# Weight units from 34 on in two transfers of 64 partitions, with at most five in flight

## The chip, the cores and the metric

The kernel runs on 8 cores of one Trainium2 chip. All eight run the same program; each computes 64 of the 512 output positions and reads all weights for itself. The metric is the device time in microseconds of the slowest core. Three runs of the kernel before gave 246.14, 242.32 and 246.31 us (median 246.14).

## The reference

The reference is one layer of a streaming encoder in float32, with width 1024, on 16 learned tokens followed by 512 frames:

```
xn = rmsnorm(h, norm1_g);  proj = xn @ w_in          # q, k, v, u, two gates
attn = stick_breaking_attention(q, k, v)             # 4 heads of 64, strictly causal
y    = s5_ssm(u, ...)                                # 32 groups, 64 complex states each
ssm  = gelu(y) * sigmoid(gelu(y) @ w_glu + b_glu)
mixed = sigmoid(gate_a) * (attn @ w_attn_proj) + sigmoid(gate_s) * (ssm @ w_ssm_proj)
h = h + mixed @ w_o
up = causal_dwconv(rmsnorm(h, norm2_g) @ w_up, conv_w, conv_b)   # 1024 -> 2 * 2816, width 3
h = h + (silu(up_gate) * up_val) @ w_down                        # 2816 -> 1024
```

What matters here is the last part. `w_up` and `w_down` are large, each is used once, and a core multiplies them with only 66 or 64 columns of activations.

## The kernel before, in words

**The weight stream.** `w_u` and `w_kv` are loaded first, on their own. All other weights come as a stream of 100 units, `w_stream`, each of 128 partitions by 1024 float32, that is 512 KB with a row of 4 KB in each partition. Units 0 to 33 are for q, the gates, the attention projection, the GLU, the SSM projection and `w_o`. Units 34 to 99 are the feed-forward part: two up units (a gate tile and a value tile) for each of 22 tiles, and one down unit for each, which follows its pair two tiles later (`ffn_order`).

**Slots.** The units lie in 37 slots of SBUF. `slot_table` gives each unit its slot, the unit that was in it before (`BEFORE`) and how often the slot has been filled (`TURN`). Some slots open late, when the tensors that share their memory are done: at unit 34 (after the attention scores), at 36 (after the attention values) and at 42 (after the SSM states were read).

**The order of issue.** SyncE (SP) issues all units in one loop (lines 345 to 383 of the kernel), in order, on one queue. Ahead of a unit it can wait for four things: the stage gates just named, the slot's last user (`used`, a count that TensorE raises at the end of each unit), and, from unit 24 on, the landing of an earlier unit (line 382). That last wait bounds how many units are in flight: four up to unit 70, three from unit 71 on. Each slot has a semaphore `raw_in`, which a landed transfer raises by 16.

**The users.** TensorE takes the units in the order of the stream. `weights(unit)` (line 1072 on) waits for the slot's semaphore. `tile_unit` (matmuls at line 1082) multiplies an up unit as 16 matmuls of 64 output rows each, twice for each of 8 blocks of rows; `slab_unit` (line 1092) does the units of the projections; `down` (line 1300) adds two matmuls of 512 columns into one bank. VectorE and ScalarE do the convolution and the product for each tile behind that. At the end VectorE and ScalarE copy the two halves of the result, and SP stores them in two transfers of 64 partitions each (line 386).

**What precedes the feed-forward part.** Until the SSM states are read, TensorE's own work and the waits between engines set the time. Unit 42 is the first unit that waits for the end of that stage.

Of the kernel before, what the change touches and what calls it, by code (L numbers as in the profile page):

```python
# [66 lines left out]
PARTS = [slice(COLS * i, COLS * (i + 1)) for i in range(P // COLS)]  # L67
# [19 lines left out]
U_Q, U_ATT, U_GLU, U_SSM, U_WO, U_UP = 0, 11, 20, 22, 26, 34  # L87
# [4 lines left out]
def ffn_order():  # L92

    pairs, downs, at = [], [], U_UP
    for f in range(KF + LAG):
        if f < KF:
            pairs.append(at)
            at += 2
        if f >= LAG:
            downs.append(at)  # L100
            at += 1
    return pairs, downs, at


UP_AT, DOWN_AT, UNITS = ffn_order()
EARLY, U_SLOTS, K_SLOTS, V_SLOTS = 7, 8, 4, 5
FIRST = EARLY + U_SLOTS + K_SLOTS + V_SLOTS
U_TURN = EARLY + 4
FLIGHT, FLIGHT_UP = 4, 3
AT_SCORES, AT_VALUES, AT_STATES = 34, 36, 42  # L110
OPENED = {AT_SCORES: 2, AT_VALUES: 3, AT_STATES: 8}
SLOTS = FIRST + sum(OPENED.values())


def slot_table():

    slot, before, turn, new, oldest = [], [], [], 0, 0
    fresh = [i < FIRST or any(a <= i < a + n for a, n in OPENED.items()) for i in range(UNITS)]
    for i in range(UNITS):
        if fresh[i]:  # L120
            slot.append(new)
            before.append(None)
            turn.append(0)
            new += 1
        else:
            slot.append(slot[oldest])
            before.append(oldest)
            turn.append(turn[oldest] + 1)
            oldest += 1
    return slot, before, turn  # L130


SLOT, BEFORE, TURN = slot_table()
HALF_OUT = KD // 2
GATES = 4
GATE_BANKS = (5, 6, 2, 3)
# [6 lines left out]
def build_program():  # L143
# [5 lines left out]
    stream_d = nc.dram_tensor("w_stream", (UNITS, P, UW), F32, kind="ExternalInput").ap()  # L149
# [10 lines left out]
    with ctx:  # L160
# [6 lines left out]
        def sem(name):  # L167
            return ctx.enter_context(nc.semaphore(name))

        def over(*groups):  # L170

            made, size = {}, 0
            for group in groups:
                st = ExitStack()
                for name, shape, *dt in group:
                    made[name] = alloc(st, name, shape, *dt)
                st.close()
                size = max(size, sum(-(-int(np.prod(shape[1:])) // 16) * 16 for _, shape, *_ in group))
            sb("under_" + groups[0][0][0], [P, size])
            return made  # L180
# [80 lines left out]
        raw = [at[f"raw{i}"] for i in range(SLOTS)]  # L261
# [7 lines left out]
        raw_in = [sem(f"raw_in{i}") for i in range(SLOTS)]  # L269
# [36 lines left out]
        def tiles_of(bank, first, count):  # L306

            return ps[:, bank, first * TW:(first + count) * TW].rearrange("p (m q) -> p m q", q=TW)[:, :, 0:W]
# [27 lines left out]
        @block.sync  # L336
        def _(sp):
            for k in range(KD):
                sp.dma_start(xraw[:, k, 1, :], x_in_d[k]).then_inc(x_in[k], 16)
                sp.dma_start(wur[:, k, :], wu_d[k]).then_inc(wu_in[k], 16)  # L340
            for i in range(2):
                sp.dma_start(kvr[i][:], wkv_d[i]).then_inc(kv_in[i], 16)
            sp.dma_start(xres[:], xwin_d).then_inc(xres_in, 16)
            for i in range(UNITS):
                if i == EARLY:

                    sp.wait_ge(u_ps, KS)
                if i == U_TURN:

                    sp.wait_ge(u_set, KS)  # L350
                    sp.dma_start(u_dram, u_s[:].rearrange("p j r c -> p j (r c)")).then_inc(u_out, 16)
                    sp.wait_ge(u_out, 16)
                    for j in range(T8):
                        p0 = GH * (T8 - 1 - j)
                        sp.dma_start(uc[p0:p0 + GH].rearrange("h g r c -> h g (r c)"),
                                     u_dram[:, j, :].rearrange("(g h) n -> h g n", h=GH)).then_inc(u_in, 16)

                if i == EARLY + U_SLOTS:

                    sp.wait_ge(k_ps, 2)  # L360
                if i == EARLY + U_SLOTS + K_SLOTS:

                    sp.wait_ge(v_ps, KT)
                    sp.dma_start(bt[:], bt_d).then_inc(bt_in, 16)
                    sp.dma_start(craw[:], c_d).then_inc(c_in, 16)
                if i == AT_SCORES:

                    sp.wait_ge(z_ps, 1)
                if i == AT_VALUES:

                    sp.wait_ge(av_ps, 1)
                if i == AT_STATES:

                    sp.wait_ge(st_read, KS)
                    sp.wait_ge(bu_ps, KS)
                if BEFORE[i] is not None:

                    sp.wait_ge(used, BEFORE[i] + 1)
                if i >= FIRST:

                    ahead = i - (FLIGHT if i < U_UP + SLOTS else FLIGHT_UP)
                    sp.wait_ge(raw_in[SLOT[ahead]], 16 * (TURN[ahead] + 1))
                sp.dma_start(raw[SLOT[i]][:], stream_d[i]).then_inc(raw_in[SLOT[i]], 16)
            for b in range(2):
                sp.wait_ge(y_set[b], 1)
                sp.dma_start(out_d[PARTS[b]], y_sb[PARTS[b]]).then_inc(out_done, 16)
            sp.wait_ge(out_done, 32)
# [112 lines left out]
        def _(act):  # L500
# [164 lines left out]
            for b in range(2):  # L665
                mine = slice(b * HALF_OUT, (b + 1) * HALF_OUT)
                act.wait_ge(h2_set, b + 1)
# [26 lines left out]
        def _(dve):  # L694
# [230 lines left out]
            for b in range(2):  # L925
                mine = slice(b * HALF_OUT, (b + 1) * HALF_OUT)
                ins = dve.tensor_tensor(gated[:, 0, mine], tiles_of(b, 0, HALF_OUT), gates[:, mine, :], ALU.mult)
            ins.then_inc(a_read, 1)
# [7 lines left out]
            for b in range(2):  # L936
                if b == 0:
                    dve.wait_ge(ssm_half, 1)
                else:
                    dve.wait_ge(used, U_SSM + KS)  # L940
                mine = slice(b * HALF_OUT, (b + 1) * HALF_OUT)
                link(dve.tensor_tensor(gated[:, 1, mine], tiles_of(SSM_BANK + b, 0, HALF_OUT),
                                       gates[:, KD + b * HALF_OUT:KD + (b + 1) * HALF_OUT, :], ALU.mult))
                dve.tensor_tensor(mixed[:, mine], gated[:, 0, mine], gated[:, 1, mine], ALU.add).then_inc(mix_set, 1)
# [51 lines left out]
        def _(pe):  # L996
# [12 lines left out]
            def whole(k, part):  # L1009
                return [x2[:, k, part, c0:c1] for _, c0, c1 in halves]  # L1010
# [58 lines left out]

            def weights(unit):  # L1070

                pe.wait_ge(raw_in[SLOT[unit]], 16 * (TURN[unit] + 1))
                return raw[SLOT[unit]][:]

            def tile_unit(unit, out, x, x_set=None):

                w_ = weights(unit).rearrange("p (k c) -> p k c", c=P)
                for k in range(KD):
                    if x_set and k % HALF_OUT == 0:
                        pe.wait_ge(x_set, k // HALF_OUT + 1)  # L1080
                    for part in PARTS:
                        ins = pe.matmul(out[part], w_[:, k, part], x[:, k, :], start=k == 0, stop=k == KD - 1)  # L1082
                ins.then_inc(used, 1)

            def slab_unit(unit, banks, xs, out_cols, first, last, half_done=None):

                w_ = weights(unit).rearrange("p (k c) -> p k c", c=out_cols)
                for k, x_ in enumerate(xs):
                    for m_ in range(out_cols // P):
                        bank, i = divmod(m_, HALF_OUT)  # L1090
                        for part in PARTS:
                            ins = pe.matmul(ps[part, banks + bank, i * TW:i * TW + W],  # L1092
                                            w_[:, k, m_ * P + part.start:m_ * P + part.stop], x_,
                                            start=first and k == 0 and i == 0, stop=last and k == len(xs) - 1,
                                            skip_group_check=True)
                        if half_done and last and m_ == HALF_OUT - 1:
                            ins.then_inc(half_done, 1)
                ins.then_inc(used, 1)
# [117 lines left out]
            for kt in range(KT - 1):  # L1216
                ins = pe.matmul(ps[:, kt, 0:HW], negones[:], aw[:, 4, :] if kt == 3 else later[:, kt],
                                start=False, stop=True, skip_group_check=True)
# [193 lines left out]
```

## Time and profile before

| | before |
|---|---|
| median of 3 runs | 246.14 us (242.32 to 246.31) |
| profiled execution, its own time | 242.1 us |
| its span, slowest core (core 0) | 240.5 us |
| spans of all cores | 235.2 to 240.5 us |
| TensorE busy, share of the span | 202.1 us, 84% |
| VectorE, ScalarE, GpSimd busy | 59%, 42%, 34% |
| moved by DMA | 63.35 MB, mean 263 GB/s |
| chain that ended last, by engine | DMA 47%, PE 27%, DVE 9%, issue 8%, ACT 7% |

PE is TensorE's matmul side, PEld its weight loads, DVE VectorE, ACT ScalarE, POOL GpSimd, SP SyncE; a name with a q is that engine's sequencer. Times in the trace are counted from the start of the span. "Issue" is time in which the engine waited for nothing that the profile shows. A transfer's time to landing runs from its issue on SP to its last semaphore update.

### The profile page before, as it was taken

The numbers are of one execution on the slowest core, as the hardware profiler recorded it, in microseconds if no ns is written. First come the engines' busy times: TensorE is split into PE (matmuls) and PEld (weight loads), VectorE is DVE, ScalarE is ACT, GpSimd is POOL, SyncE is SP. The second block draws the span as 40 slices with busy tenths as digits, with TensorE's granted clock in tenths as the row PEclk, the third lists the DMA queues.
The fourth block names the chain that finished last, engine by engine and source line by source line (L and its number), as shares of the span: only waits on it lengthen the run. The fifth ranks groups of instructions, "written<-read, shape, count | busy, mean of one in ns | idle before, by whom it ended". The sixth has DMA issues, their size and how long they took to land.

```text
span 240.5 us, 8622 instructions; the slowest of 8 cores (235.2 to 240.5 us)
## 1 busy us (share of the span) xinstructions
PE 202.1 (84%) x3384; PEld 175.2 (73%) x3384; DVE 142.9 (59%) x324; ACT 99.9 (42%) x220; POOL 82.9 (34%) x98
## 2 busy tenths in 40 slices
PE   6868999999989753899899899486999999977583
PEld 6757999999889752788686478476888877765330
DVE  0598986997399981898989320246255544534221
ACT  2793849269849027631313400164234333323110
POOL 1265277889898878426460000000000000000000
PEclk9795999999999997699999999997999999999967
DMA  6999994969996999996928999999988888989841
GB/s 145 251 326 320 302 347 164 245 266 157 280 315 200 279 283 345 314 307 156 279 100 217 326 314 318 322 322 333 311 274 307 260 258 275 286 268 282 279 161 44
DMA packets 19495, 63.35 MB, mean 263 GB/s; under 512 B 2304, under 2 KB 3456, under 8 KB 19200
## 3 DMA queue, kind: packets, MB, share of 16 engines
q1 hardware_dynamic: 18880, 62.02, 83.4%
q10 hardware_dynamic: 576, 0.79, 1.3%
q8 instruction: 27, 0.44, 0.8%
q14 instruction: 12, 0.10, 0.2%
HBM read 61.59 MB, written 1.21 MB: 261 GB/s over the span
## 4 chain that ended last, share of the span: by engine, by line
DMA 47%; PE 27%; DVE 9%; issue 8%; ACT 7%; SPq 1%; DVEq 0%; ACTq 0%
DMA raw<-w_stream 44%; PE ps L1082 6%; PE ps L1020 5%; DMA wur<-w_u 3%; PE ps L1144 2%; PE ps L1066 2%; PE ps L1178 2%; PE ps L1300 2%; DVE u_s L798 2%; PE ps L1053 1%; PE ps L1227 1%; PE ps L1184 1%; PE ps L1213 1%; DVE sinw L757 1%; DVE sm L723 1%
## 5 line engine op out<-in xcount | busy, mean ns | idle before, releaser
L1082 PEld LDWEIGHTS ps<-z,raw 128*64 128x64 f32 x1408 | 48.8, 138 | 20.6 <-issue 19.3
L1082 PE MATMUL ps<-z,raw 128*64 128x66 f32 x1408 | 49.2, 223 | 10.8 <-issue 5.8
L683 ACT ACTIVATE cv<-ut,cols 128x64 f32<-128x64 f32 x44 | 17.0, 433 | 32.5 <-DVE ut L977 32.3
L1300 PE MATMUL ps<-raw,act 128*64 128x512 f32 x88 | 27.5, 664 | 1.0 <-DMA raw<-w_stream 0.9
L1020 PE MATMUL ps<-x,wuh 128*128 128x264 f32 (+1 forms) x128 | 22.3, 318 | 5.0 <-DVE x L710 3.4
L986 DVE SCALAR_TENSOR_TENSOR cv<-ut,cols,cv 128x64 f32<-128x64 f32 x88 | 21.2, 281 | 6.2 <-ACT cv L683 5.1
L1020 PEld LDWEIGHTS ps<-x,wuh 128*128 128x128 f32 x128 | 19.8, 219 | 6.0 <-issue 6.0
L977 DVE TENSOR_TENSOR ut<-ps,nv 128x132 f32<-128x132 f32 x22 | 6.5, 295 | 26.5 <-PE ps L1082 26.3
L1082 PE MATMUL ps<-xw,raw 128*64 128x66 f32 x576 | 19.1, 223 | 2.9 <-issue 2.9
L1082 PEld LDWEIGHTS ps<-xw,raw 128*64 128x64 f32 x576 | 17.8, 137 | 4.5 <-issue 4.4
L1144 PE MATMUL ps<-vh,x 128*128 128x256 f32 x80 | 15.4, 285 | 0.0
L1144 PEld LDWEIGHTS ps<-vh,x 128*128 128x128 f32 x80 | 12.6, 188 | 0.1
L710 DVE SCALAR_TENSOR_TENSOR x<-xraw,cols,x 128x530 fp32r<-128x530 f32 x8 | 10.1, 1264 | 3.6 <-ACT sq L521 2.6
L419 POOL TENSOR_TENSOR acc<-acc,sq 128x530 f32<-128x530 f32 x6 | 8.9, 1484 | 9.1 <-ACT sq L521 8.8
L1020 PE MATMUL ps<-x,wul 128*128 128x264 f32 x64 | 12.0, 316 | 0.1
L401 POOL TENSOR_TENSOR g_tmp<-pw,braw 128x512 f32<-128x512 f32 x8 | 11.5, 1437 | 1.1
L401 POOL TENSOR_TENSOR g_in<-g_in,g_tmp 128x512 f32<-128x512 f32 x8 | 11.4, 1431 | 1.1
L687 ACT ACTIVATE cv<-cv 128x64 f32<-128x64 f32 x22 | 5.6, 256 | 14.9 <-DVE cv L986 14.9
L1144 PE MATMUL ps<-vl,x 128*128 128x256 f32 x40 | 11.2, 281 | 0.0
L1006 PE MATMUL ps<-x,kh 128*128 128x264 f32 x64 | 10.6, 288 | 0.0
L1092 PEld LDWEIGHTS ps<-mixed,raw 128*64 128x64 f32 x256 | 7.8, 137 | 3.8 <-issue 3.8
L1092 PE MATMUL ps<-mixed,raw 128*64 128x66 f32 x256 | 8.3, 223 | 2.7 <-issue 2.6
(226 smaller groups left out, 389.1 us busy)
## 6 DMA issues: line engine op xcount, KB each, us to landing
raw<-w_stream SPq DMA_DIRECT2D x100, 512.0 KB, 6.7
xraw<-x_seq SPq DMA_DIRECT2D x8, 265.0 KB, 8.6
wur<-w_u SPq DMA_DIRECT2D x8, 256.0 KB, 9.1
kr<-w_kv SPq DMA_DIRECT2D x1, 1024.0 KB, 14.4
vr<-w_kv SPq DMA_DIRECT2D x1, 1024.0 KB, 16.8
u_turn<-u_s SPq DMA_DIRECT2D x1, 928.0 KB, 7.7
uc<-u_turn SPq DMA_DIRECT2D x8, 116.0 KB, 4.0
bt<-scan_bt SPq DMA_DIRECT2D x1, 512.0 KB, 5.1
```

The costliest lines, as they stand in the source:

```text
L401: link(pool.tensor_tensor(o, a, b, op))
L419: pool.tensor_tensor(acc[:], acc[:], sq[k % 2][:], ALU.add).then_inc(acc_set, 1)
L683: act.activation(cv[f % 2][:, part], ut[f % 2][:, part, 0:OWN], ACT.Identity, bias=cols[:, C_CB + t:C_CB + t + 1], scale=cols[:, C_CW + t: ...
L710: dve.scalar_tensor_tensor(x2[:, k, 1, :], xraw[:, k, 1, :], cols[:, C_G1 + k:C_G1 + k + 1], x2[:, k, 0, :].bitcast(F32), ALU.mult, ALU.su ...
L977: dve.tensor_tensor(ut[f % 2][:], up_bank(f)[:, 0:2 * TW].rearrange("p (m q) -> p m q", q=TW)[:, :, 0:W], rate2, ALU.mult).then_inc(ut_set, 1)
L986: dve.scalar_tensor_tensor(cv[f % 2][:, part], ut[f % 2][:, part, tap:tap + OWN], cols[:, t:t + 1], cv[f % 2][:, part], ALU.mult, ALU.add)\
L1006: ins = pe.matmul(o, w_, x_, start=start and i == 0, stop=stop and i == 2)
L1020: ins[m_] = pe.matmul(ps[:, 2 * m_ + half, 0:c1 - c0], w_[:, k, m_ * P:(m_ + 1) * P], x_, start=k == 0 and i == 0, stop=k == KD - 1 and i ...
L1082: ins = pe.matmul(out[part], w_[:, k, part], x[:, k, :], start=k == 0, stop=k == KD - 1)
L1092: ins = pe.matmul(ps[part, banks + bank, i * TW:i * TW + W], w_[:, k, m_ * P + part.start:m_ * P + part.stop], x_, start=first and k == 0 ...
L1144: ins = pe.matmul(o, x2[:, k, a, tok], b[:, k, :], start=k == 0 and n == 0, stop=k == KD - 1 and n == 2)
L1300: ins = pe.matmul(ps[PARTS[half], DOWN_BANK, :], hidden[:, k, :], w_[:, half * D // 2:(half + 1) * D // 2], start=False, stop=k == KF - 1, ...
```

## The change

From unit 34 on, SP issues two transfers for each unit, partitions 0 to 63 and then partitions 64 to 127. The first waits until unit i-3 has landed whole, the second until unit i-2 has landed whole. So when the first goes out, at most the two halves of i-2, the two of i-1 and itself are under way (five), and with the second at most four. Units 24 to 33 keep their four units in flight. A half raises the slot's semaphore by 16, so a table `LANDED` replaces the count by turns, and TensorE waits for the count of the whole unit. The limit of three units from unit 71 on is gone.

```diff
-FLIGHT, FLIGHT_UP = 4, 3
+LIMITED, FLIGHT, FLIGHT_FIRST, FLIGHT_SECOND, SPLIT_FROM = 24, 4, 3, 2, 34
...
+def pieces(i):
+    return 1 if i < SPLIT_FROM else 2
+
+
+def landed_table():
+
+    landed = []
+    for i in range(UNITS):
+        start = landed[BEFORE[i]] if BEFORE[i] is not None else 0
+        landed.append(start + 16 * pieces(i))
+    return landed
+
+
+LANDED = landed_table()
...
                 if BEFORE[i] is not None:
 
                     sp.wait_ge(used, BEFORE[i] + 1)
-                if i >= FIRST:
-
-                    ahead = i - (FLIGHT if i < U_UP + SLOTS else FLIGHT_UP)
-                    sp.wait_ge(raw_in[SLOT[ahead]], 16 * (TURN[ahead] + 1))
-                sp.dma_start(raw[SLOT[i]][:], stream_d[i]).then_inc(raw_in[SLOT[i]], 16)
+                if i < SPLIT_FROM:
+                    if i >= LIMITED:
+
+                        sp.wait_ge(raw_in[SLOT[i - FLIGHT]], LANDED[i - FLIGHT])
+                    sp.dma_start(raw[SLOT[i]][:], stream_d[i]).then_inc(raw_in[SLOT[i]], 16)
+                else:
+                    for rows, flight in zip(PARTS, (FLIGHT_FIRST, FLIGHT_SECOND)):
+                        sp.wait_ge(raw_in[SLOT[i - flight]], LANDED[i - flight])
+                        sp.dma_start(raw[SLOT[i]][rows], stream_d[i][rows]).then_inc(raw_in[SLOT[i]], 16)
...
-                pe.wait_ge(raw_in[SLOT[unit]], 16 * (TURN[unit] + 1))
+                pe.wait_ge(raw_in[SLOT[unit]], LANDED[unit])
```

## Rows read from the trace of the kernel before

**Rows 1.** Spans and granted TensorE clock of cores 0 and 5, and the dies.
```profile
core 0: 240.5 us, clock 0.943
...
core 5: 235.2 us, clock 0.966
...
die 0 (median of its cores): 238.2 us, clock 0.958
die 1 (median of its cores): 237.3 us, clock 0.956
```

**Rows 2.** The page's chain that ended last, by engine and by line.
```profile
DMA 47%; PE 27%; DVE 9%; issue 8%; ACT 7%; SPq 1%; DVEq 0%; ACTq 0%
DMA raw<-w_stream 44%; PE ps L1082 6%; PE ps L1020 5%; DMA wur<-w_u 3%; PE ps L1144 2%; PE ps L1066 2%; PE ps L1178 2%; PE ps L1300 2%; DVE u_s L798 2%; PE ps L1053 1%; PE ps L1227 1%; PE ps L1184 1%; PE ps L1213 1%; DVE sinw L757 1%; DVE sm L723 1%
```

**Rows 3.** The same chain in order of time: start us, us, what.
```profile
124.75 0.33 SPq L383
...
125.65 9.04 DMA raw<-w_stream
...
225.02 7.53 DMA raw<-w_stream
232.55 0.14 issue
232.69 3.69 PE ps L1300 x8
```

**Rows 4.** SP's timeline from 124 us on: start us, us, operation.
```profile
124.75 104.17 SPq L383 DMA_DIRECT2D raw<-w_stream  x58
```

**Rows 5.** SP's waits, 125 to 233 us: total us, times, longest us.
```profile
SPq L382 <- DMA raw<-w_stream: 74.9, 54, 3.4
```

**Rows 6.** Windows of core 0, units 42 to 70 and 71 to 99.
```profile
core 0: us, PE busy (x) PEld busy (x) DVE busy (x) ACT busy (x) POOL busy (x), PEclk, DMA share, GB/s
130.40:178.00 47.60, 39.36 (x908) 33.25 (x908) 17.39 (x57) 12.63 (x32) 0.00 (x0) 0.96 0.97 311
180.40:232.50 52.10, 44.39 (x1022) 34.69 (x1018) 23.60 (x96) 16.43 (x48) 0.00 (x0) 0.98 0.89 274
```

**Rows 7.** PE's timeline, 200 to 226 us: start us, us, instructions [idle before].
```profile
200.36 0.22 PE L1082 MATMUL ps<-z,raw 128*64 128x66 f32 x1
...
203.09 0.22 PE L1082 MATMUL ps<-z,raw 128*64 128x66 f32 x1
...
219.96 1.14 PE L1082 MATMUL ps<-z,raw 128*64 128x66 f32 x32
222.58 1.16 PE L1082 MATMUL ps<-z,raw 128*64 128x66 f32 x32 [1.48 <-DMA raw<-w_stream]
```

**Rows 8.** Windows: a store of 128 partitions, a store of 64.
```profile
48.00:52.00 4.00, 4.00 (x35) 4.00 (x34) 3.90 (x5) 3.08 (x14) 3.71 (x3) 1.00 0.99 393
238.40:239.10 0.70, 0.00 (x0) 0.00 (x0) 0.00 (x0) 0.00 (x0) 0.00 (x0) 1.00 0.90 196
```

**Rows 9.** The DMA view: packets, and three of its 15 kinds of transfer.
```profile
DMA packets 19495, 63.35 MB, mean 263 GB/s; under 512 B 2304, under 2 KB 3456, under 8 KB 19200
...
raw<-w_stream SPq DMA_DIRECT2D x100, 512.0 KB, 6.7
...
y_own<-y_sb SPq DMA_DIRECT2D x2, 128.0 KB, 2.3
...
sm<-scan_rates ACTq DMA_DIRECT2D x1, 24.0 KB, 4.7
```

**Rows 10.** Units issued from 40 to 41 us, onto an empty queue.
```profile
DMA to landing us min/median/max: 4.3/5.6/6.8
```

**Rows 11.** Units issued from 174 to 229 us, three in flight.
```profile
DMA to landing us min/median/max: 4.4/5.7/7.5
```

**Rows 12.** The instructions of the weight units: duration ns min/median/max, first and last.
```profile
L1082 PE MATMUL ps<-z,raw x1408: 218/222/371, 155.8 to 229.6; 128*64 128x66 f32 x176
...
L383 SPq DMA_DIRECT2D raw<-w_stream x100: 327/328/6826, 13.1 to 228.6; - x100
```

**Rows 13.** PE's timeline, 152 to 166 us.
```profile
152.67 2.34 PE L1092 MATMUL ps<-mixed,raw 128*64 128x66 f32 x72 [2.63 <-issue]
...
165.23 1.15 PE L1082 MATMUL ps<-z,raw 128*64 128x66 f32 x17 [2.24 <-issue]
```

## The prediction

> **What bounds the kernel now.** I read the spans first, then the chain that ended last, then the stretch that the chain names. The slowest core, 0, takes 240.5 us and the fastest 235.2, the dies are level [rows 1]: no core is a case of its own, and core 0 can be read for all. The chain gives 44% of the span to the weight stream alone [rows 2]. In order of time that share is one piece: from the issue of a unit at 124.75 us the chain goes from landing to landing and leaves the stream only at 232.55, when the last down units begin [rows 3]. In that stretch SP issues 58 units, 42 to 99 [rows 4], and spends 74.9 of its 108 us waiting for an earlier unit to land [rows 5]. No wait for a slot (`used`) stands among SP's waits there. So the line that the change rewrites, the limit on units in flight, paces the last 107.80 us.
>
> The pace has two levels. With four units in flight the engines move 311 GB/s and are 0.97 busy; with three they move 274 and are 0.89 busy [rows 6]. For a unit of 512 KB (524,288 bytes) that is 524.3/311 = 1.69 us and 524.3/274 = 1.91 us.
>
> TensorE is close behind. It takes 203.09 - 200.36 = 2.73 us for three units, 0.91 us each, and waits for the stream by name first at 222.58 us [rows 7]. A slower stream therefore lengthens the end one for one; a faster one helps only until TensorE is the bound.
>
> **The change, part by part.** *Units 34 to 41, the table and the waits of TensorE: nothing.* These units are issued ahead of 124.75 us and used in the feed-forward part, whose first matmul is at 155.8 us [rows 12]; what a slower landing costs lies in those thirty us. If it did not, TensorE's first up units would wait. TensorE's waits keep their number and only count to 32 for a unit.
>
> *Twice the issues.* One takes 0.33 us on SP [rows 12], so 58 more cost 19 us of a queue that waits for 74.9 [rows 5]: covered. The later issue of a pair goes out 0.33 us later at most, which is inside the waits too. Behind SP's waits there are only later units and the two stores of the result. If the cover went, SP would need 0.66 us a unit, still well under any pace here.
>
> *The depth.* When unit j has landed, SP issues the second half of j+2 and the first half of j+3 back to back. In flight are then two and a half units, where there were four or three. The second half of j+2 has to land before j+2 can release the next two, so two periods cover one time to landing: 2T = L. An idle queue lands a whole unit in 4.3 us at the least [rows 10]. Half of the bytes save half of the 524.3/393 = 1.33 us that a full-speed transfer needs [rows 8], so L is at least 4.3 - 0.67 = 3.63 and T at least 1.82 us, with nothing queued ahead. With three in flight, the same reasoning gives 4.3/3 = 1.43, and 1.91 was measured, as landing takes 5.7 and not 4.3 [rows 11]. The halves have little ahead of them by then, so I put the depth by itself at 1.82 to 1.95.
>
> *The shape.* The trace before has no load of 64 partitions. The nearest row is the store of the result, 64 partitions each time: 196 GB/s with the engines 0.90 busy, where the store of 128 partitions moved 393 at 0.99 [rows 8]. It is not that only half of the engines work. Under 512 B there are 2304 packets; 128 of these are the 192-byte rows of the scan rates (24 KB over 128 partitions), and the other 2176 are 16 for each of the 136 transfers of the DMA view [rows 9]. So each transfer, a store of 64 partitions too, ends on 16 engines, and these are busy for twice as long per byte. A unit at that speed takes 524.3/196 = 2.68 us. What stays open is whether that holds when a lower and an upper half are queued together. If each half is limited for itself, engines that have drifted apart work on different halves and go at full speed.
>
> The bounds of T are thus 1.69 (four units' pace kept, nothing lost to shape or depth) and 2.68 (every half as slow as a lone one). An engine finds its fellows on the same half about as often as on the other, so I take the mean, 2.18. It lies nearer to the load rows than to the store, which was alone. The loop's own bound of 1.82 is below it, so depth adds nothing on top.
>
> **The sum.** Units 42 to 70: 29 x (2.18 - 1.69) = 14.2 us. Units 71 to 98: 28 x (2.18 - 1.91) = 7.6 us. The first unit lands up to 0.7 us sooner. Together +21 us. Behind the stream nothing changes: from 232.55 to the end of the profiled execution's own time, 242.1 us, are 9.5 us. So 242.1 + 21 = **263 us**. That execution lies at the fast end of the runs shown (median 246.14, of which two of three are near 246); the sum is against 242.1, and a median that stands higher in the same way would add up to 4.
>
> **A rule against this change.** The lone half's 196 GB/s against 393 stands in [rows 8]. The Trainium skill ("SBUF — State Buffer", "Can I just issue two DMAs to hit both halves?") says no: two concurrent transfers, one at partition 0 and one at 64, ran only 6% faster than one. By that rule no drift helps; the sum by it is rival C's. The trace shows the half speed of a lone half and cannot show two together.
>
> **The rivals.**
>
> *A, the forecast:* halves partly overlap, T from 1.95 to 2.45. That gives 29 x 0.26 + 28 x 0.04 = 9 us to 29 x 0.76 + 28 x 0.54 = 37 us, 251 to 279. Chance 0.42.
>
> *B, depth alone:* halves of both kinds hide each other wholly, and the loop sets T at 1.82 to 1.95. At 1.91 the later units lose nothing and the earlier 29 x 0.22 = 6.4 us: 248.5. At 1.82 it is 3.8 - 2.5 = +1.3: 243. For it: five halves are always queued, and drift between engines is what a late landing of one engine makes. Against it: the engines start together whenever the queue runs dry, which at 0.89 busy [rows 6] it does. Chance 0.22, of which 0.15 within 2%.
>
> *C, lockstep:* the engines stay on the same half. 29 x 0.99 + 28 x 0.77 = 50 us: 292. For it: [rows 8]. Against it: the loads already stop and go, which separates the engines. Chance 0.16.
>
> *D, faster:* smaller pieces land so much sooner that two and a half units keep the pace of four. At 1.69 throughout, units 71 to 98 gain 28 x 0.22 = 6.2 us: 236. It can't be much more: TensorE began unit 92 at 219.96 [rows 7] and has seven units of 0.91 and its tail to do. TensorE's stalls without a shown cause, 2.63 and 2.24 us, fall in the stretch with most in flight [rows 13]; a shorter queue may take them away, but TensorE has time in hand there. D decides from T under 1.73, since 57 x 0.08 = 5 us is 2%. Against it: 1.73 is below the loop's 1.82. Chance 0.20.
>
> **The numbers.** About 2%, 5 us, is what a measurement here can tell from no change. Slower: A, C and 0.07 of B, 0.65. Same: 0.15. Faster: D, 0.20. The range 238 to 288 leaves out most of D (0.12) and the upper part of C (0.07). A's own range is 251 to 279.
>
> **What would show it.** Steps right: SP's timeline has 116 issues from near 124.75 us on; the window behind it moves some 240 GB/s (524.3/2.18) with a busy share of 0.9 or more; TensorE waits for the stream by name from near unit 76 (which it used about 16 x 0.91 = 15 us ahead of unit 92, near 205 us, and which would land at 129 + 34 x 2.18 = 203), some 18 us before it did; the spans grow by 21. Depth alone shows as 270 to 288 GB/s at a busy share below 0.89. Lockstep shows as 196 to 205 GB/s at a share near 1. The forecast is wrong if that window moves 300 GB/s or more, or if a half lands in clearly under 3.6 us in the full stream, so that the loop turns faster than I allow.

## The result: 281.74 us, slower by 15%

The changed kernel takes 281.74 us (median of 4 runs, 279.4 to 282.27). The kernel before took 245.6 us beside it (242.32 to 246.31). The ratio is 1.154, with an interval of 1.138 to 1.170. The forecast was 263 us and a range to 288. The direction holds, but the loss of 36 us is far above the 21 us forecast.

The profiled execution of the changed kernel took 279.4 us. These are its spans; all cores are longer alike, so it is again not a matter of one core. (Some executions of these kernels run some per cent longer, often with the cores of one die at a lower clock; the comparisons leave those out, and where only such an execution was profiled, `e1_columns`, `e2_deep` and `e5_stride`, the rows below are from cores 0, 2 and 6.)

```profile
core 5: 277.9 us, clock 0.903
...
die 0 (median of its cores): 274.5 us, clock 0.894
die 1 (median of its cores): 275.1 us, clock 0.908
```

The page's chain that ended last shows where the time went. The weight stream has 57% of a longer span, where it had 44% [rows 2]:

```profile
DMA 60%; PE 25%; ACT 4%; issue 4%; DVE 3%; SPq 1%; POOL 0%; ACTq 0%; DVEq 0%; POOLq 0%
DMA raw<-w_stream 57%; PE ps L1040 6%; PE ps L1026 4%; PE ps L1164 4%; PE ps L1102 3%; DMA wur<-w_u 3%; PE ps L1086 1%; PE ps L1247 1%; PE ps L1233 1%; PE ps L1204 1%; PE ps L1198 1%; PE ps L1073 1%; PE ps L1150 1%; DVE wul L733 1%; PE ps L1237 1%
```

SP's timeline (start us, us, operation) has all 132 halves in one piece; a second view of it, from 124.2 us on, gives the first half of unit 42:

```profile
102.83 165.45 SPq L403 DMA_DIRECT2D raw<-w_stream  x132
...
124.26 0.47 SPq L403 DMA_DIRECT2D raw<-w_stream  x1
```

Unit 42 thus starts where it did (124.75, [rows 3]), and PE's timeline has the first up matmul at 153.98 us, sooner than the 155.8 of [rows 12]. Nothing was lost ahead of the feed-forward part. The loss is in the pace behind it, which the windows of core 5 show (columns as in [rows 6]):

```profile
130.00:268.00 138.00, 100.35 (x1980) 78.64 (x1980) 40.58 (x152) 28.74 (x78) 0.00 (x0) 0.87 0.92 213
180.00:225.00 45.00, 30.99 (x548) 22.28 (x544) 13.24 (x54) 9.26 (x27) 0.00 (x0) 0.84 0.94 218
```

213 GB/s is 524.3/213 = 2.46 us a unit, against 1.69 and 1.91 before. At the same time the DMA engines are 0.92 busy, between the 0.97 and the 0.89 of before [rows 6]: the same bytes keep them busy for longer. TensorE now starves. These are its waits for the stream (total us, times, longest), 33.4 us in 29 waits, the first at 189.64 us where [rows 7] has it at 222.58, and the end of the chain:

```profile
PE ps L1102 <- DMA raw<-w_stream: 21.4, 17, 3.6
PE ps L1320 <- DMA raw<-w_stream: 12.0, 12, 2.0
```

```profile
267.82 4.76 DMA raw<-w_stream
272.58 0.14 issue
272.71 1.09 PE ps L1320 x4
```

The stream ends at 272.58. The tail behind it, to the end of the execution's own 279.4 us, is 6.8 us, where it was 9.5. The DMA view says how the halves ran (KB each, median us to landing), and the instruction's row what an issue takes (ns, min/median/max):

```profile
DMA packets 20552, 63.36 MB, mean 228 GB/s; under 512 B 3360, under 2 KB 4512, under 8 KB 20256
...
raw<-w_stream SPq DMA_DIRECT2D x132, 256.0 KB, 5.0
```

```profile
L403 SPq DMA_DIRECT2D raw<-w_stream x132: 465/470/2452, 102.8 to 267.8; - x132
```

Packets under 512 B rose from 2304 [rows 9] to 3360, that is by 1056 = 66 x 16. Each of the 66 additional transfers ended on 16 engines, as the prediction had inferred. And a half of 256 KB takes 5.0 us to land, hardly less than a whole unit did with three in flight (5.7, [rows 11]).

### The profile page after: what moved, and what is told of

Its sections match the earlier page's. It is cut to its first block, busy times and chain, and to the rows that moved or that the text cites. A ratio compares the mean times of both kernels' runs of the same rounds, so it can differ in the third digit from the quotient of the medians.

```text
span 277.9 us, 8754 instructions; the slowest of 8 cores (270.5 to 277.9 us)
## 1 busy us (share of the span) xinstructions
PE 215.8 (78%) x3384; PEld 183.2 (66%) x3384; DVE 141.7 (51%) x324; ACT 99.7 (36%) x220; POOL 82.8 (30%) x98
## 2 busy tenths in 40 slices
DMA packets 20552, 63.36 MB, mean 228 GB/s; under 512 B 3360, under 2 KB 4512, under 8 KB 20256
## 4 chain that ended last, share of the span: by engine, by line
DMA 60%; PE 25%; ACT 4%; issue 4%; DVE 3%; SPq 1%; POOL 0%; ACTq 0%; DVEq 0%; POOLq 0%
DMA raw<-w_stream 57%; PE ps L1040 6%; PE ps L1026 4%; PE ps L1164 4%; PE ps L1102 3%; DMA wur<-w_u 3%; PE ps L1086 1%; PE ps L1247 1%; PE ps L1233 1%; PE ps L1204 1%; PE ps L1198 1%; PE ps L1073 1%; PE ps L1150 1%; DVE wul L733 1%; PE ps L1237 1%
## 5 line engine op out<-in xcount | busy, mean ns | idle before, releaser
L1102 PEld LDWEIGHTS ps<-z,raw 128*64 128x64 f32 x1408 | 56.3, 159 | 41.0 <-issue 38.7
L1102 PE MATMUL ps<-z,raw 128*64 128x66 f32 x1408 | 58.6, 245 | 24.7 <-DMA raw<-w_stream 21.4
L1320 PE MATMUL ps<-raw,act 128*64 128x512 f32 x88 | 29.1, 695 | 12.0 <-DMA raw<-w_stream 12.0
L1040 PE MATMUL ps<-x,wuh 128*128 128x264 f32 (+1 forms) x128 | 21.2, 306 | 5.0 <-DVE x L730 2.8
L1040 PEld LDWEIGHTS ps<-x,wuh 128*128 128x128 f32 x128 | 18.7, 206 | 6.1 <-issue 6.1
L1320 PEld LDWEIGHTS ps<-raw,act 128*64 128x64 f32 x88 | 7.0, 152 | 15.3 <-issue 15.2
L1164 PE MATMUL ps<-vh,x 128*128 128x256 f32 x80 | 15.4, 286 | 0.0
L730 DVE SCALAR_TENSOR_TENSOR x<-xraw,cols,x 128x530 fp32r<-128x530 f32 x8 | 9.2, 1148 | 3.4 <-ACT sq L541 2.7
L421 POOL TENSOR_TENSOR g_in<-pw,braw 128x512 f32<-128x512 f32 x8 | 10.5, 1316 | 1.2 <-POOL g_in L421 0.4
L1040 PEld LDWEIGHTS ps<-x,wul 128*128 128x128 f32 x64 | 10.2, 215 | 0.9 <-issue 0.9
```

The costliest lines, as they stand in the source:

```text
L421: link(pool.tensor_tensor(o, a, b, op))
L730: dve.scalar_tensor_tensor(x2[:, k, 1, :], xraw[:, k, 1, :], cols[:, C_G1 + k:C_G1 + k + 1], x2[:, k, 0, :].bitcast(F32), ALU.mult, ALU.su ...
L1040: ins[m_] = pe.matmul(ps[:, 2 * m_ + half, 0:c1 - c0], w_[:, k, m_ * P:(m_ + 1) * P], x_, start=k == 0 and i == 0, stop=k == KD - 1 and i ...
L1164: ins = pe.matmul(o, x2[:, k, a, tok], b[:, k, :], start=k == 0 and n == 0, stop=k == KD - 1 and n == 2)
L1320: ins = pe.matmul(ps[PARTS[half], DOWN_BANK, :], hidden[:, k, :], w_[:, half * D // 2:(half + 1) * D // 2], start=False, stop=k == KF - 1, ...
```

## The experiments

Three costs could make up the loss. **Shape**: a transfer of partitions 0 to 63 or 64 to 127 keeps the DMA engines busy for longer. **Depth**: two and a half units in flight are too few. **Pieces**: twice the transfers, with their issues and completions. All ratios are to the kernel before in the same session (243.5 to 244.3 us). Windows are 180 to 225 us, a stretch in which the cores shown still stream; columns are as in [rows 6].

**e1_columns: halves by columns, the same depth and pieces.**

```diff
-                    for rows, flight in zip(PARTS, (FLIGHT_FIRST, FLIGHT_SECOND)):
+                    for rows, flight in zip((slice(0, UW // 2), slice(UW // 2, UW)), (FLIGHT_FIRST, FLIGHT_SECOND)):
...
-                        sp.dma_start(raw[SLOT[i]][rows], stream_d[i][rows]).then_inc(raw_in[SLOT[i]], 16)
+                        sp.dma_start(raw[SLOT[i]][:, rows], stream_d[i][:, rows]).then_inc(raw_in[SLOT[i]], 16)
```

> Each unit from 34 on comes in two halves by columns (128 partitions, 2 KB of each row) and not by partitions; the number of transfers, their 256 KB, their waits and the five in flight stay as in the changed kernel. Theory 1 (shape: a transfer that touches one half of the partitions is slow, whatever is queued beside it): packets are fast again, 270 to 285 GB/s in the stream, 243 to 250 us. Theory 2 (depth: two and a half units in flight are too few): as slow as the change, about 280 us. Theory 3 (twice as many transfers, each with its issue and its completion): about 280 us too.

Measured: 270.08 us, ratio 1.103 (1.093 to 1.114). Neither theory alone fits: two thirds of the loss remain without the shape. The window, and the time to landing from 135 to 225 us:

```profile
180.00:225.00 45.00, 33.08 (x591) 24.49 (x589) 12.59 (x53) 8.62 (x26) 0.00 (x0) 0.79 0.75 228
```

```profile
DMA to landing us min/median/max: 2.5/4.5/6.4
```

The DMA engines are 0.75 busy and not 0.94. Here they do run dry, as the depth theory wants: 524.3/228 = 2.30 us a unit, and twice that is 4.6, the median landing of 4.5. The prediction's loop, 2T = L, is met; its L of 3.63 is not.

**e2_deep: lower and upper halves, up to eight in flight.**

```diff
-LIMITED, FLIGHT, FLIGHT_FIRST, FLIGHT_SECOND, SPLIT_FROM = 24, 4, 3, 2, 34
+LIMITED, FLIGHT, FLIGHT_FIRST, FLIGHT_SECOND, SPLIT_FROM = 24, 4, 4, 4, 34
```

> Halves by partitions as in the change, but both halves of unit i wait for unit i-4, so that up to eight are in flight, the bytes of four whole units. Theory 1 (shape): still slow, 205 to 230 GB/s, 265 to 285 us. Theory 2 (depth): the pace of four whole units comes back, 300 GB/s or more, 236 to 246 us. Theory 3 (number of transfers): 270 to 285 us, with the DMA engines less busy than in the change.

Measured: 263.97 us, about 1.08, from a single comparable run and so with no interval.

```profile
180.00:225.00 45.00, 36.13 (x767) 29.55 (x763) 17.50 (x71) 12.08 (x35) 0.00 (x0) 0.88 1.04 241
```

Now the engines hardly pause (the share adds up the times of packets, so it can pass 1), and still move only 241 GB/s, 2.18 us a unit. That is the shape's own limit, and it is what the prediction took for it.

**e3_whole3: whole units, three in flight from 34 on.**

```diff
-                    ahead = i - (FLIGHT if i < U_UP + SLOTS else FLIGHT_UP)
+                    ahead = i - (FLIGHT if i < U_UP else FLIGHT_UP)
```

> The kernel before with whole units, three in flight from unit 34 on and not only from 71 on. It prices depth alone without any split. The prediction's row (1.91 us a unit with three in flight against 1.69 with four, 29 units) gives +6 us, 248 to 252 us. Theory 2 (depth is what the change lost) needs far more than this step from four to three to leave room for +36 from three to two and a half: 255 us or more. Theory 1: 246 to 252.

Measured: 247.31 us, 1.010 (1.005 to 1.015). From four to three costs 1%, some 2.5 us and so less than half of the 6 us that the row arithmetic gives. Most of what the depth lost lies below three.

**e7_whole2: whole units, two in flight.**

```diff
-                    ahead = i - (FLIGHT if i < U_UP + SLOTS else FLIGHT_UP)
+                    ahead = i - (FLIGHT if i < U_UP else 2)
```

> The kernel before with whole units, two in flight from unit 34 on. Depth theory: two periods cover the landing of a whole unit; with a landing near 5.2 us the period is 2.6 us, 200 GB/s, 282 to 295 us; with the least landing on record, 4.3 us, it is 2.15 us and 262 us. Piece theory: depth is cheap and half as many transfers are good, 250 to 256 us.

Measured: 277.56 us, 1.137 (1.126 to 1.148). The window, and the time to landing from 135 to 235 us:

```profile
180.00:225.00 45.00, 33.95 (x553) 24.49 (x551) 12.96 (x53) 9.25 (x27) 0.00 (x0) 0.76 0.66 211
```

```profile
DMA to landing us min/median/max: 3.1/5.0/7.0
```

524.3/211 = 2.48 us a unit, twice 2.48 is 4.97, the landing is 5.0. With so short a queue the engines are 0.66 busy, at most one unit is ahead, and a unit still takes 5.0 us in the median, not the 3.1 of the quickest. The semaphore updates in the traces show a part of what fills the time. Mean us from issue, over the units or halves issued after 135 us on the core named:

```
                       first engine   ninth of 16   last engine
e7_whole2   (core 7)       3.37           3.75          4.87
e1_columns  (core 0)       3.05           3.46          4.43
after       (core 5)       3.80           4.15          4.99
```

The last of 16 engines lands 1.2 to 1.5 us behind the first. A release counts that last one. (Both halves of a unit raise one semaphore, so an update of one half can be counted to the other; the last update of a unit, which releases, is exact.)

**e6_columns33: column halves, six in flight.** The edit of `e1_columns`, and

```diff
-LIMITED, FLIGHT, FLIGHT_FIRST, FLIGHT_SECOND, SPLIT_FROM = 24, 4, 3, 2, 34
+LIMITED, FLIGHT, FLIGHT_FIRST, FLIGHT_SECOND, SPLIT_FROM = 24, 4, 3, 3, 34
```

> Column halves (all 128 partitions), but both halves of unit i wait for unit i-3: six halves in flight, the bytes of three whole units, in twice as many transfers as with three whole units. Depth theory (the column halves with 3 and 2 cost +10% because two periods have to cover one landing of about 4.6 us): now three periods cover one landing, and the time comes back to that of three whole units, 244 to 250 us. Piece theory (twice the transfers cost by themselves): 255 to 268 us.

Measured: 255.25 us, 1.047 (1.040 to 1.054).

```profile
180.00:225.00 45.00, 43.01 (x950) 37.71 (x946) 20.94 (x85) 14.58 (x43) 0.00 (x0) 0.87 0.88 263
```

Half a unit more in flight wins back 5.6 points of the 10.3. But three whole units took 1.010: at equal bytes in flight the pieces themselves cost 3.7 points. Both theories had a share: 255.25 is just inside the 255 to 268 of the piece theory, and the 244 to 250 of the depth theory missed. A column half also has rows of 2 KB where a whole unit has 4 KB. That the rows are the cost is unlikely, as the next run has as many pieces with rows of 4 KB and takes the same as `e1_columns`; at three units it was not tried.

**e5_stride: even and odd partitions, otherwise the change.**

```diff
-                    for rows, flight in zip(PARTS, (FLIGHT_FIRST, FLIGHT_SECOND)):
+                    for rows, flight in zip((slice(0, P, 2), slice(1, P, 2)), (FLIGHT_FIRST, FLIGHT_SECOND)):
```

> Two transfers of 64 partitions for each unit as in the change, the even partitions and then the odd ones, with the same waits. Theory 1 in the form that one end of the partitions is the bottleneck (0 to 63 against 64 to 127): each transfer now touches both ends, so the stream goes back to 260 to 285 GB/s and the time to 243 to 255 us. Theory 1 in the form that any transfer of 64 partitions is slow: 205 to 220 GB/s, about 280 us. Theories 2 and 3: about 280 us.

Measured: 269.34 us, 1.100 (1.091 to 1.109), the same as the column halves and not the 243 to 255 expected. The depth, still at five, kept the time from telling more; the busy share does:

```profile
180.00:225.00 45.00, 33.65 (x614) 25.86 (x610) 14.40 (x59) 10.15 (x30) 0.00 (x0) 0.80 0.81 241
```

Engines are 0.81 busy where lower and upper halves made them 0.94. (The core shown is the quickest of the execution profiled, which took 275.9 us. Over its eight cores the window has 213 to 243 GB/s at shares of 0.72 to 0.81; with the change it is 214 to 222 GB/s at 0.90 to 0.95.) With a fuller queue the time says it too:

**e13_stride44: even and odd partitions, eight in flight.** Both edits above (`FLIGHT_FIRST, FLIGHT_SECOND` = 4, 4).

> Even and odd partitions as the two transfers of a unit, both waiting for unit i-4 (eight in flight). With the queue full only the shape can slow the stream. If lower against upper partitions is what is slow: 290 to 310 GB/s and the time of the column halves at this depth, 246 to 252 us. If any transfer of 64 partitions is slow: 240 GB/s with the DMA engines always busy, 262 to 268 us, as with lower and upper halves.

Measured: 247.42 us, 1.010 (1.004 to 1.017).

```profile
180.00:225.00 45.00, 40.34 (x880) 33.01 (x878) 18.81 (x77) 12.89 (x38) 0.00 (x0) 0.87 0.98 295
```

295 GB/s against the 241 of `e2_deep`: same bytes, same 64 partitions, same 4 KB rows, same depth, and the same time on SP for an issue (0.47 to 0.55 us). What is slow is not a transfer of 64 partitions. It is a transfer that stays in the lower or the upper 64.

**e9_alt_deep: lower and upper halves, eight in flight, the order turned with each unit.** The edit of `e2_deep`, and

```diff
-                    for rows, flight in zip(PARTS, (FLIGHT_FIRST, FLIGHT_SECOND)):
+                    for rows, flight in zip(PARTS if i % 2 else PARTS[::-1], (FLIGHT_FIRST, FLIGHT_SECOND)):
```

> As the run with partition halves and up to eight in flight, but the order of the two halves changes with each unit (lower, upper, upper, lower, ...), so that two halves of the same partitions follow each other in the queue. If a half is slow because the engines work on the same half at the same time, longer stretches on one half leave less chance to drift apart: 215 to 230 GB/s, 272 to 285 us. If a transfer of 64 partitions is slow for any other reason, order can't matter: 240 GB/s and 263 to 267 us as before.

Measured: 281.64 us, again from a single comparable run (no interval), against 263.97 of `e2_deep`.

```profile
180.00:225.00 45.00, 32.53 (x677) 27.31 (x679) 15.11 (x62) 12.03 (x33) 0.00 (x0) 0.89 1.04 225
```

The engines are as busy (1.04) and move less. Order matters, and longer stretches on one half make it worse. That agrees with halves that contend with their own kind, and with engines that gain from being apart; neither was measured engine by engine, since the packet records name no engine.

**e10_columns44, e11_parts33: the rest of the table.** Edits as above, with 4, 4 for column halves and 3, 3 for lower and upper halves.

> Column halves with both halves of unit i waiting for unit i-4 (eight in flight). It fills the table of depth against shape: with partition halves the same depth ran at about 240 GB/s with the DMA engines always busy. If that was the shape: 295 to 315 GB/s here, and a time near that of four whole units to the end plus what the pieces cost, 248 to 256 us. If twice the transfers limit the stream by themselves: 260 GB/s as with three and three, 256 us or more.

Measured: 247.89 us, 1.018 (1.011 to 1.025).

```profile
180.00:225.00 45.00, 36.01 (x818) 29.14 (x816) 17.64 (x72) 12.35 (x36) 0.00 (x0) 0.94 0.99 303
```

> Partition halves with both halves of unit i waiting for unit i-3 (six in flight). Column halves at this depth took +4.7%, partition halves with 3 and 2 took +15%, with 4 and 4 about +8%. If shape and depth add: 4.7 + 5 = about +10%, 267 us. If the slower of the two bounds alone counts (depth 2.02 us a unit, shape 2.2): no more than with 4 and 4, 262 to 266 us.

Measured: 267.38 us, 1.096 (1.090 to 1.101): shape and depth add, as the first of the two readings said. (The second ended at 266 us, so the margin is narrow.)

```profile
180.00:225.00 45.00, 33.80 (x723) 26.08 (x717) 16.60 (x68) 11.57 (x34) 0.00 (x0) 0.93 1.03 232
```

Ratio to the kernel before, and GB/s as the median of the eight cores from 180 to 210 us, where every core of every kernel still streams (the kernel before itself has 3 or 4 units in flight):

| units in flight | whole units | column halves | lower and upper halves | even and odd |
|---|---|---|---|---|
| 2 | 1.137, 219 | | | |
| 2.5 | | 1.103, 232 | **1.154, 218** (the change) | 1.100, 217 (cores 214 to 247) |
| 3 | 1.010, 275 | 1.047, 259 | 1.096, 236 | |
| 4 | 1.014, 317 | 1.018, 307 | 1.08, 242 | 1.010, 303 |

The shape costs 5 to 6 points at every depth. The depth costs 5.6 from three units to two and a half for column halves, 5.8 for lower and upper halves. The pieces cost 3.7 at three units and nothing that shows at four. One way through the table makes up the 15.4 points of the change: 1.0 for three units, 3.7 for the pieces, 5.6 for the last half unit, 5.1 for the shape. By another way the shares would be others.

**e8_whole4 and e12_late4: is there something to win?** The first keeps four whole units in flight to the end, the second only for the last 15 units.

```diff
-                    ahead = i - (FLIGHT if i < U_UP + SLOTS else FLIGHT_UP)
+                    ahead = i - FLIGHT                                                       # e8_whole4
+                    ahead = i - (FLIGHT if i < U_UP + SLOTS or i >= 85 else FLIGHT_UP)       # e12_late4
```

> The kernel before with whole units, four in flight to the end (the limit of three from unit 71 on taken away). Rival D of the prediction, a pace of 1.69 us kept to the end: -6 us, 236 to 240 us. If TensorE or the cores' sharing of memory takes it back: 242 to 246 us.

Measured: 248.21 us, 1.014 (1.006 to 1.023): slower, though the stream does run faster. The window, PE's waits from 126 to 246 us, and the first line of the chain from 200 us on:

```profile
180.00:225.00 45.00, 39.94 (x882) 33.02 (x879) 18.96 (x77) 13.24 (x39) 0.00 (x0) 0.87 0.96 316
```

```profile
PE ps L1082 <- issue: 5.7, 4, 2.5
PE ps L1092 <- issue: 4.9, 2, 2.9
PE ps L1300 <- issue: 3.1, 1, 3.1
```

```profile
by line: PE ps L1082 54.7%; PE ps L1300 26.9%; issue 5.4%; DVE y_sb L992 1.4%; DVE cv L986 1.3%; ACT cv L683 0.9%; DVE ut L977 0.6%; ACT cv L687 0.6%; DVE act L970 0.5%; DVEq L984 0.1%; DVEq L973 0.0%; DVEq L976 0.0%; DVEq L968 0.0%; DVEq L
```

316 GB/s in the window, and the stream is gone from the chain. TensorE bounds instead. Why that ends 1.4% later than before stays open. On this core, 0, the stalls without a shown cause add up to 13.7 us, against 9.0 on core 0 of the kernel before; but over all cores they are 8.9 to 18.3 us here and 9.0 to 13.3 there. (With three in flight from unit 34 on, `e3_whole3`, they are 3.3 to 8.2, so a fuller queue may lengthen them; that a fourth unit behind unit 70 does so is not shown.) The granted clock does not explain it either. In mean it is 0.87 of 2.4 GHz in this window, where the first of these rows, the kernel before (core 0), has 1.00; but the second, `e3_whole3` (core 7) with three in flight, has only 0.79:

```profile
180.00:225.00 45.00, 40.50 (x956) 32.53 (x951) 21.31 (x87) 15.04 (x44) 0.00 (x0) 1.00 0.89 273
180.00:225.00 45.00, 42.01 (x853) 35.71 (x851) 18.42 (x75) 12.60 (x37) 0.00 (x0) 0.79 0.84 265
```

Over whole runs the mean of the eight cores was 0.916 to 0.932 in the four runs of `e8_whole4`, and 0.905 to 0.918 in the seven of the kernel before beside them. So it is the profiled execution of the kernel before, with 0.957, that had an unusually high clock. At the lower clock TensorE has less time in hand than the prediction read there: it is 42.0 of 45 us busy in the second row. A faster stream then finds little left to win.

> The kernel before, with four whole units in flight again from unit 85 on (three from 71 to 84). TensorE waits for the stream only near the end, and four in flight all the way lost time to TensorE's own stalls. If the two can be had apart: 15 x 0.22 = 3 us less stream, 240 to 243 us against 244. If the stalls come back at once: 244 to 246 us.

Measured: 245.16 us, 1.004 (1.000 to 1.008). No gain. On none of its cores does TensorE wait for the stream by name from 126 us on. No version tried beats the kernel before.

## Why the prediction was wrong

- **The bound, the place and the sign were right.** The last stretch is paced by the limit on units in flight. All of the loss lies in it, and it lengthens the end. The stream ended at 272.58 us, 19 us after the 232.55 + 21 = 253.55 of the forecast. The pace makes 57 x (2.46 - 2.18) = 16 us of this; with a tail 2.7 us shorter than forecast, 16 us are left between 263 and the profiled 279.4.
- **"So depth adds nothing on top" is the step that failed.** The prediction took the larger of two bounds, 2.18 for the shape and 1.82 for the loop. They do not exclude each other: the loop counts landings, and the shape makes each half's landing longer. Column halves land in 4.5 us and give 2.30 us a unit; lower and upper halves land in 5.0 and give 2.46, again twice T = L. Shape alone gives 2.18 (`e2_deep`).
- **The loop's own term was mis-sized.** "L is at least 4.3 - 0.67 = 3.63" is the least on record less half a transfer. The loop runs on the typical landing, and that includes the wait for the last of 16 engines. 4.5 was measured, so T is 2.30 and not 1.82 to 1.95. Rival B's 243 to 248 us fell with it: that depth without the shape takes 270.
- **"Twice the issues" was priced at nothing.** An issue took 0.47 us and not the 0.33 of the sum. SP's queue does cover the issues even so: from 124 to 268 us it still waits for 69.2 us. But the pieces cost 3.7 points at three units in flight. Which part of a piece it is, the second issue behind the first (0.33 to 0.39 us with column halves) or the second completion, was not separated and stays open.
- **The shape's term came out, in part by luck.** The mean of 1.69 and 2.68, 2.18, is what the run with a full queue has (`e2_deep`, core 2; its cores have 237 to 253 GB/s, 2.21 to 2.07 us). But the reason for the mean, that an engine finds its fellows on the same half about as often as on the other, was not measured, and turning the order moved the pace to 2.33 (225 GB/s, `e9_alt_deep`). The inference of 16 engines from the count of small packets was right.
- **The rule against the change came nearer than the forecast, in part by luck.** By the Trainium skill ("SBUF — State Buffer", "Can I just issue two DMAs to hit both halves?") the sum was rival C's 292. Two kinds of half together moved 213 GB/s against the lone half's 196 [rows 8], 9% more, close to the 6% that the Trainium skill states there. With eight in flight they moved 23% more, 241, and there the measurement differs from that rule. Rival C also put the whole loss on the shape, while 10.3 of the 15.4 points are lost without it (`e1_columns`). The Trainium skill's table of ports on the same page ("Door 1: The DMA port swizzle") puts partitions 0 to 63 on one half of the ports and 64 to 127 on the other; that even and odd partitions are free of the cost (295 GB/s) agrees with it.
- **Rival D was wrong in its ceiling too.** The faster stream it assumes was made in `e8_whole4`, and the kernel took 1.4% longer.

## What to carry to other kernels

Where a loop is paced by a limit in flight, work out the limit in landings: periods per landing times the pace is the landing's typical length, with the slowest engine in it, and not the shortest one on record. Halving the transfer shortens it far less than by half (5.0 to 4.5 us here), so fewer bytes in flight are paid for in pace. If a load must be split, split it so that each part still touches the lower and the upper partitions (columns, or every second partition).

## What the runs showed of the hardware

- Two transfers of even and odd partitions are free of the cost that lower and upper ones have: 295 against 241 GB/s at equal size, depth and row length.
- An issue of 64 partitions takes SP 0.47 to 0.55 us, one of 128 partitions 0.33 to 0.39.
- A weight stream of 316 GB/s from 180 to 225 us, where the kernel before has 274 for its last units [rows 6], won nothing (1.014): TensorE was the bound by then.
